# Moving two small steps of DeltaNet to other engines and laying out the matmul tiles at multiples of 2048 bytes

## The chip, the cores and the metric

The kernel runs on one core of a Trainium2 chip. The metric is device time in microseconds (us), as the median of several executions; the kernel before took 515.37 us (three runs, 515.11 to 515.82).

The core has a matrix engine (TensorE, PE in the profile), three elementwise engines (VectorE or DVE, ScalarE or ACT, GpSimd or POOL) and SyncE (SP), which here only issues DMAs. Each engine works through its own instructions in order and waits on semaphores for the others.

## The reference

One layer of a hybrid decoder trunk, for a sequence of 256 tokens and a width of 2048, all in float32:

```
h    = rms_norm(x, norm_w)                    # x: (1, 256, 2048)
proj = h @ w_in                               # 2048 -> 8204 columns
# 4 retention heads, 6 gated DeltaNet heads, 6 MoBA attention heads, 128 wide each;
# each group's output is multiplied by silu of its own gate columns
y    = concat([y_ret, y_gdn, y_moba])         # (1, 256, 2048)
out  = x + y @ w_out
```

The change touches the DeltaNet heads. In the reference they do this in chunks (the kernel takes chunks of 128 tokens):

```
g_cum = cumsum(g)                             # log decay, per head and chunk
decay = exp(where(causal, g_cum[:, None] - g_cum[None, :], -inf))
m     = where(strict, (k_beta @ k.T) * decay, 0)
wu    = triangular_solve(m + I, rhs)          # needs the inverse of a unit lower triangle
qk    = (q @ k.T) * decay
```

## The kernel before

**The projection.** PE does the projection and the output product with weights and activations that are each split into a high and a low float32r part (`w_hi`, `w_lo`; `hT[:, k, 0]` and `hT[:, k, 1]` for x, `yT` likewise for the concatenated head outputs), and adds three products: high by high, high by low, low by high. A weight tile of 128 x 1024 is loaded by DMA into one of 8 buffers `w_raw`; ACT makes its high part by a rounding copy (`high_part`, L474), DVE its low part by a subtraction (`low_part`, L365); both have 4 buffers.

**Units and groups.** PE's main stream is cut into units (`unit(v)`), 8 units to a weight tile, 64 to a group. Tile n is needed from unit 8n on, and PE waits there for its low part (`wait_lo`). Group 0 to 5 are the six DeltaNet sections, in which x is the moving operand and the weights are stationary: a 512-column matmul with `w_hi` (L1510, in a section's last unit L1507) and a 256-column one with `w_lo` (L1511, L1506). Group 6 to 15 are the other heads, with x stationary and the weights moving: three 512-column matmuls per half unit pair (L1532, L1534, L1535), 10 groups x 8 tiles x 12 = 960 matmuls. Group 16 to 19 are the output product, the same three lines with `yT` stationary, 4 x 8 x 12 = 384 matmuls.

**The order of the rest.** Every engine's program walks through the units (`advance(u)`) and places its other work at fixed unit numbers between the parts of the main stream: for ACT the high parts, evacuations of PSUM (L489), first convolution taps (L512); for DVE the low parts and convolutions (L1043); for POOL `add_halves` (L875, L879), which finishes a DeltaNet section from `ev` into `raw`. PE itself inserts the small matmuls of the heads at fixed units. So an engine that is late delays what stands behind it in its own queue, and PE at the next wait.

**DeltaNet, pair by pair.** The six heads are done in three pairs j = 0, 1, 2. Per pair PE spreads the cumulative log decay over rows (`decay_rows`, at unit 130, 166, 228); `decay_clip` on DVE (L1150) takes the row's value minus the column's and its minimum with 0, for the four blocks of the pair, into `dd`; `decay_exp` on ACT (L627) takes the exponential into `ee`; `decay_mask` on DVE (L1155) makes `er`. PE makes the gram matrices (`prepare`, at unit 144, 198, 262), DVE the norms and the scaled lower triangles `mT` (`norms`, `lower`). `inverse_of_pairs` on DVE (L1185, L1188) then makes the inverses of the 2 x 2 diagonal blocks in `gs`: four multiplications of a 32-partition block by a mask, and an addition of a stacked identity. From unit 290 on `solve` doubles the blocks of all heads together, PE and DVE by turns, beginning with `turn(0)`, which transposes `gs`.

**Addresses.** Tiles lie one behind the other in each partition, in the order of the `sb(...)` calls. `w_raw` begins at byte 16,512, `w_hi` at 49,280, `w_lo` at 65,664 and `hT` at 82,048, each at byte 128 modulo 2048. `yT` is the last tile, at 195,392, which is 832 modulo 2048. `home` is a second name for `yT`'s bytes, used before the head outputs are there (for the `gs` of the solve among others).

Of the kernel before, what the change touches and what calls it, by code (L numbers as in the profile page):

```python
# [19 lines left out]
F32 = mybir.dt.float32  # L20
# [5 lines left out]
P = 128  # L26
# [109 lines left out]
def layer(nc, x, norm_w, w_in, conv_w, a_log, dt_bias, ret_norm_w, gdn_norm_w, q_norm_w, k_norm_w, w_out,  # L136
          table, out):
    ctx = ExitStack()
    with ctx:
# [9 lines left out]

        w_raw = sb("w_raw", [P, NRAW, TK * 512])  # L150
        w_hi = sb("w_hi", [P, NSPLIT, TK * 512], F32R)
        w_lo = sb("w_lo", [P, NSPLIT, TK * 512], F32R)
        hT = sb("hT", [P, KC, 2, T], F32R)
        cst = sb("cst", [P, K_COLS])
# [24 lines left out]
        ab = sb("ab", [P, 16, C, GDN])  # L179
        rb = sb("rb", [P, T])  # L180
        wab = sb("wab", [P, KC, QUART])
        bias = sb("bias", [P, 2, GDN])
        sm = sb("sm", [P, 128 + 44 * GDN // 2])

        with nc.sbuf_tensor("home", [P, KC * 2 * T], F32) as home:
            pass
        yT = sb("yT", [P, KC, 2, T], F32R)
# [276 lines left out]
        def _(act):  # L464
# [160 lines left out]
            def decay_exp(j):  # L625
                act.wait_ge(S("clip_done"), 4 * (j + 1))
                act.activation(ee[:, :, :], dd[:, :, :], ACT.Exp).then_inc(S("exp_decay"), 1)  # L627
# [187 lines left out]
            prepare(0, 102, 112, 142)  # L815
            prepare(1, 156, 187, 178)
            prepare(2, 228, 252, 246)
# [17 lines left out]
        def _(pool):  # L835
# [31 lines left out]

            def add_halves(g, s):

                n = 4 * g + s  # L870
                if n < FIRST_EV:
                    return
                pool.wait_ge(S("ev_done"), n + 1)
                raw_free(g, s)
                pool.tensor_tensor(ev[:, n % 2, 0:T], ev[:, n % 2, 0:T], ev[:, n % 2, T:2 * T], ALU.add).then_inc(S("halves"), 1)  # L875
                if n == FIRST_EV:
                    pool.wait_ge(S("rb_done"), 1)
                pool.wait_ge(S("halves"), n + 1 - FIRST_EV)
                pool.tensor_tensor(raw[:, g % 2, s, PAD:], ev[:, n % 2, 0:T], rb[:, :], ALU.mult).then_inc(S("evac"), 1)  # L879

# [43 lines left out]

            def norms(j, u):

                advance(u)
                pool.wait_ge(S("g_nk"), j + 1)
                a, b = scalars_of(j)["rk"][0], scalars_of(j)["nk"][0]
                power(a, b, 4).then_inc(S("g_pow"), 1)  # L930
# [5 lines left out]
            norms(0, 152)  # L936
            norms(1, 208)
            norms(2, 256)
# [18 lines left out]
        def _(dve):  # L957
# [135 lines left out]
            def decay_sums():  # L1093

                dve.wait_ge(S("cum_psum"), 1)
                link(dve.tensor_copy(ab[:, A_GC], mx[1][:, 0:C * GDN].rearrange("p (c h) -> p c h", c=C)))
                link(dve.tensor_scalar(ab[:, A_NGC], ab[:, A_GC], -1.0, None, ALU.mult))
                dve.tensor_tensor(ab[:, A_T2, 0, :], mx[1][:, C * GDN:(C + 1) * GDN], ab[:, A_GC, 0, :], ALU.subtract).then_inc(S("gc_done"), 1)
# [46 lines left out]
            def decay_clip(j):  # L1145

                dve.wait_ge(S("gcb"), j + 1)
                for n in range(4):
                    h, c = n // 2, n % 2
                    dve.tensor_scalar(dd[:, n, :], mx[3][:, n * P:(n + 1) * P], ab[:, A_NGC, c, 2 * j + h:2 * j + h + 1], 0.0,  # L1150
                                      ALU.add, ALU.min).then_inc(S("clip_done"), 1)

# [26 lines left out]
            def inverse_of_pairs(j):  # L1179
# [6 lines left out]
                dve.wait_ge(S("gs_pairs"), 4 * j + 4)  # L1186
# [23 lines left out]
            def turn(l):  # L1210

                dve.wait_ge(S("gs"), GDN // 2 + l)
                dve.transpose(gm[:, :, :].rearrange("p n c -> p (n c)"), gs[:, :, :].rearrange("p n c -> p (n c)")).then_inc(S("gm"), 1)
# [200 lines left out]
            decay_clip(0)  # L1414
# [10 lines left out]
            inverse_of_pairs(0)  # L1425
            advance(160)
            queries(0)
            decay_clip(1)
# [18 lines left out]
            inverse_of_pairs(1)  # L1447
            advance(228)
            queries(1)
            decay_clip(2)  # L1450
# [470 lines left out]
```

## Time and profile before

| | before |
|---|---|
| median of three runs | 515.37 us (515.11 to 515.82) |
| the profiled execution | 515.08 us |
| its span, first to last instruction | 512.9 us |
| PE busy | 507.0 us (99%) |
| DVE busy | 340.6 us (66%) |
| ACT busy | 277.6 us (54%) |
| POOL busy | 144.4 us (28%) |
| granted TensorE clock | 1.0 (2.4 GHz) |
| HBM read, written | 89.00 MB, 2.10 MB |

The profile is that of one execution. Busy time of PE is no measure of its pace: matmuls are pipelined, their ends are modelled, and one that is held up is shown as longer. The distance from one start to the next is what counts. Times in the timeline are counted from the span's start.

### The profile page before, as it was taken

To read this page: it belongs to the slowest core of one execution; us is meant where nothing else is said; L and a number is where in the kernel's file an instruction comes from. 1 tells how busy PE (TensorE), PEld (TensorE's weight loads), DVE (VectorE), ACT (ScalarE), POOL (GpSimd) and SP (SyncE) were. 2 spreads that over 40 slices of the span, in tenths; PEclk is the share of its full clock that TensorE was granted. 3 is DMA by queue.
4 is the path that set the end of the run, shared out by engine and by line. 5 is a ranking of instruction groups with operands and counts; after the bars stand their busy time and mean duration, and the time that the engine had idled before them with its cause. 6 is when DMAs were issued, how large, how long until landed. Compare 5 with 4: busy or idle time off the path is not lost.

```text
span 512.9 us, 8906 instructions
## 1 busy us (share of the span) xinstructions
PE 507.0 (99%) x3454; PEld 425.6 (83%) x3454; DVE 340.6 (66%) x523; ACT 277.6 (54%) x455; POOL 144.4 (28%) x196
## 2 busy tenths in 40 slices
PE   8999999999999999999999999999999999999997
PEld 6888888888888888888888888888888888888885
DVE  5979999989776876564457455655467555646551
ACT  5776665754357676564537354665555456344340
POOL 5764343416131312134054115105010410330000
PEclk9999999999999999999999999999999999999999
DMA  8999646665745465573985696856765547767611
GB/s 278 314 291 251 171 125 165 183 174 152 192 117 135 124 164 146 142 191 70 277 214 140 165 230 166 219 161 179 203 167 164 176 152 226 223 187 227 247 41 41
DMA packets 151532, 92.21 MB, mean 180 GB/s; under 512 B 12515, under 2 KB 140482, under 8 KB 151490
## 3 DMA queue, kind: packets, MB, share of 16 engines
q1 hardware_dynamic: 148000, 89.46, 63.7%
q10 hardware_dynamic: 3490, 2.18, 1.6%
q8 instruction: 27, 0.44, 0.4%
q14 instruction: 15, 0.12, 0.1%
HBM read 89.00 MB, written 2.10 MB: 178 GB/s over the span
## 4 chain that ended last, share of the span: by engine, by line
PE 90%; DVE 5%; SPq 1%; DMA 1%; issue 1%; ACT 0%; ACTq 0%; POOL 0%; DVEq 0%; POOLq 0%
PE pj L1532 20%; PE pj L1535 20%; PE pj L1534 20%; PE pj L1510 11%; PE pj L1511 5%; DVE w_lo L365 2%; DVE big L1043 1%; SPq L422 1%; DMA w_raw<-in_w_in_dram 1%; PE mx L1692 1%; PE mx L1745 1%; PE pj L1588 1%; PE mx L1727 1%; PE pj L1507 1%; PE pj L1605 1%
## 5 line engine op out<-in xcount | busy, mean ns | idle before, releaser
L365 DVE TENSOR_TENSOR w_lo<-w_raw,w_hi 128x1024 fp32r<-128x1024 f32 x160 | 199.9, 1258 | 82.0 <-ACT w_hi L474 81.4
L474 ACT ACTIVATE w_hi<-w_raw 128x1024 fp32r<-128x1024 f32 x158 | 166.4, 1057 | 125.7 <-PE pj L1535 106.8
L1532 PE MATMUL pj<-w_hi,hT 128*128 128x512 f32 x320 | 126.5, 395 | 0.0
L1534 PE MATMUL pj<-w_hi,hT 128*128 128x512 f32 x320 | 126.3, 395 | 0.0
L1535 PE MATMUL pj<-w_lo,hT 128*128 128x512 f32 x320 | 124.8, 390 | 0.0
L1510 PE MATMUL pj<-hT,w_hi 128*128 128x512 f32 x300 | 109.4, 404 | 0.6 <-DVE w_lo L365 0.6
L1511 PE MATMUL pj<-hT,w_lo 128*128 128x256 f32 x300 | 83.8, 279 | 0.0
L1532 PEld LDWEIGHTS pj<-w_hi,hT 128*128 128x128 f32 x320 | 60.1, 188 | 12.2
L1535 PEld LDWEIGHTS pj<-w_lo,hT 128*128 128x128 f32 x320 | 60.1, 188 | 12.1
L1534 PEld LDWEIGHTS pj<-w_hi,hT 128*128 128x128 f32 x320 | 60.2, 188 | 11.5
L1510 PEld LDWEIGHTS pj<-hT,w_hi 128*128 128x128 f32 x300 | 56.3, 188 | 15.3 <-DVE w_lo L365 2.8
L904 POOL COPY mT<-mT 32x128 f32<-32x128 f32 x80 | 38.0, 475 | 78.8 <-DVE mT L1318 74.4
L1511 PEld LDWEIGHTS pj<-hT,w_lo 128*128 128x128 f32 x300 | 56.6, 189 | 0.5
L1532 PE MATMUL pj<-w_hi,yT 128*128 128x512 f32 x128 | 50.8, 397 | 0.0
L1535 PE MATMUL pj<-w_lo,yT 128*128 128x512 f32 x128 | 50.2, 392 | 0.0
L1534 PE MATMUL pj<-w_hi,yT 128*128 128x512 f32 x128 | 49.9, 390 | 0.0
L838 POOL TENSOR_TENSOR sm<-sm,cst 128x4 f32<-128x4 f32 (+2 forms) x12 | 16.2, 1347 | 114.4 <-DVE sm L1370 42.0
L875 POOL TENSOR_TENSOR ev<-ev 128x256 f32<-128x256 f32 x22 | 24.1, 1097 | 76.9 <-ACT ev L489 76.9
L1043 DVE SCALAR_TENSOR_TENSOR big<-raw,pcol,big 128x256 f32<-128x256 f32 x54 | 33.0, 613 | 1.4
L1535 PEld LDWEIGHTS pj<-w_lo,yT 128*128 128x128 f32 x128 | 24.0, 188 | 5.5
L1534 PEld LDWEIGHTS pj<-w_hi,yT 128*128 128x128 f32 x128 | 24.0, 188 | 5.2
L1532 PEld LDWEIGHTS pj<-w_hi,yT 128*128 128x128 f32 x128 | 24.1, 188 | 4.8
(240 smaller groups left out, 531.3 us busy)
## 6 DMA issues: line engine op xcount, KB each, us to landing
w_raw<-in_w_in_dram SPq DMA_DIRECT2D x256, 256.0 KB, 3.5
w_raw<-in_w_out_dram SPq DMA_DIRECT2D x64, 256.0 KB, 3.9
big<-in_x_dram SPq DMA_DIRECT2D x9, 256.0 KB, 4.9
out_dram<-sq ACTq DMA_DIRECT2D x7, 256.0 KB, 5.6
big<-in_x_dram SPq DMA_DIRECT2D x3, 512.0 KB, 7.4
cst<-table_dram SPq DMA_DIRECT2D x1, 682.0 KB, 11.0
kq<-vr SPq DMA_DIRECT2D x32, 16.0 KB, 1.9
big<-in_x_dram SPq DMA_DIRECT2D x2, 128.0 KB, 2.7
```

Source lines behind the costliest of these rows:

```text
L365: eng.tensor_tensor(w_lo[:, n % NSPLIT, :], w_raw[:, n % NRAW, :], w_hi[:, n % NSPLIT, :].bitcast(F32), ALU.subtract).then_inc(S("lo"), 1)
L422: sp.dma_start(dst[:, k:k + UPT // TK], src[:, k:k + UPT // TK]).then_inc(S(f"w_in{n % NRAW}"), 16)
L474: act.activation(w_hi[:, n % NSPLIT, :], w_raw[:, n % NRAW, :], ACT.Copy).then_inc(S("hi_done"), 1)
L838: return pool.tensor_tensor(sm[:, dst:dst + n], sm[:, src:src + n], cst[:, K_POW:K_POW + n], ALU.pow)
L875: pool.tensor_tensor(ev[:, n % 2, 0:T], ev[:, n % 2, 0:T], ev[:, n % 2, T:2 * T], ALU.add).then_inc(S("halves"), 1)
L904: ins = pool.tensor_copy(dst[i:i + QUART, :, a:a + QUART], src[a:a + QUART, :, i:i + QUART])
L1043: ins = dve.scalar_tensor_tensor(dst, raw_of(j, h, i, slice(k, k + T)), tap, dst, ALU.mult, ALU.add)
L1510: pe.matmul(pj[s][:, :], high, hT[:, kc].rearrange("p a t -> p (a t)"), start=first, stop=False)
L1511: ins = pe.matmul(pj[s][:, 0:T], low, hT[:, kc, 0, :], start=False, stop=False)
L1532: ins = pe.matmul(bank[:, :], src[:, kc, 0, tok], hi[:, k, :], start=first, stop=False)
L1534: pe.matmul(bank[:, :], src[:, kc, 1, tok], hi[:, k, :], start=False, stop=False)
L1535: ins = pe.matmul(bank[:, :], src[:, kc, 0, tok], lo[:, k, :], start=False, stop=last)
```

## The change

It has three parts.

1. `decay_clip` is removed from DVE. ACT does its work at the head of `decay_exp`: Relu of (column's value minus row's value), with scale -1 and the column's value as bias, four instructions per pair, and then the exponential with scale -1. With it goes the small DVE operation that kept the negative sums (`A_NGC`). ACT's place for it is 5 units behind PE's `decay_rows` (unit 135, 171, 233) where the exponential alone stood at 142, 178, 246. A wait on `er1` keeps ACT from overwriting `ee` before DVE has read it.
2. `inverse_of_pairs` for the pairs 0 and 1 goes from DVE to POOL, behind unit 166 and unit 228 of POOL's order; each of its steps waits for the one before by a semaphore. Pair 2 stays on DVE. `turn(0)` waits for both.
3. The layout: `ab`, `rb`, `bias` and a pad of 64 bytes come first and `w_raw` begins at byte 18,432 = 9 x 2048; `w_hi`, `w_lo` and `hT` follow as before, and `yT` (with `home`) comes directly behind `hT`. All five begin at byte 0 modulo 2048. The other tiles follow in their old order.

```diff
+        ab = sb("ab", [P, 16, C, GDN])
+        rb = sb("rb", [P, T])
+        bias = sb("bias", [P, 2, GDN])
+        sb("pad", [P, QUART // 2])
         w_raw = sb("w_raw", [P, NRAW, TK * 512])
         w_hi = sb("w_hi", [P, NSPLIT, TK * 512], F32R)
         w_lo = sb("w_lo", [P, NSPLIT, TK * 512], F32R)
         hT = sb("hT", [P, KC, 2, T], F32R)
+        with nc.sbuf_tensor("home", [P, KC * 2 * T], F32) as home:
+            pass
+        yT = sb("yT", [P, KC, 2, T], F32R)
         cst = sb("cst", [P, K_COLS])
...
-        ab = sb("ab", [P, 16, C, GDN])
-        rb = sb("rb", [P, T])
         wab = sb("wab", [P, KC, QUART])
-        bias = sb("bias", [P, 2, GDN])
...
             def decay_exp(j):
+                act.wait_ge(S("gcb"), j + 1)
+                for n in range(4):
+                    h, c = n // 2, n % 2
+                    act.activation(dd[:, n, :], mx[3][:, n * P:(n + 1) * P], ACT.Relu, scale=-1.0,
+                                   bias=ab[:, A_GC, c, 2 * j + h:2 * j + h + 1]).then_inc(S("clip_done"), 1)
+                if j:
+                    act.wait_ge(S("er1"), j)
                 act.wait_ge(S("clip_done"), 4 * (j + 1))
-                act.activation(ee[:, :, :], dd[:, :, :], ACT.Exp).then_inc(S("exp_decay"), 1)
+                act.activation(ee[:, :, :], dd[:, :, :], ACT.Exp, scale=-1.0).then_inc(S("exp_decay"), 1)
...
-            prepare(0, 102, 112, 142)
-            prepare(1, 156, 187, 178)
-            prepare(2, 228, 252, 246)
+            prepare(0, 102, 112, U_ROWS[0] + 5)
+            prepare(1, 156, 187, U_ROWS[1] + 5)
+            prepare(2, 228, 252, U_ROWS[2] + 5)
...
+            def inverse_of_pairs(j):
+
+                pool.wait_ge(S("mt"), 4 * j + 4)
+                pool.wait_ge(S("evac"), scaled_here[0])
+                pool.wait_ge(S("g_pow"), j + 1)
+                mine = slice(4 * j, 4 * j + 4)
+                for a in range(0, P, QUART):
+                    if a:
+                        pool.wait_ge(S("moved"), moved[0])
+                    first = cst[a:a + QUART, K_FIRST_T:K_FIRST_T + QUART].unsqueeze(1).broadcast_to([QUART, 4, QUART])
+                    pool.tensor_tensor(gs[a:a + QUART, mine, :], mT[a:a + QUART, mine, a:a + QUART], first, ALU.mult).then_inc(S("moved"), 1)
+                    moved[0] += 1
+                pool.wait_ge(S("moved"), moved[0])
+                stack = cst[:, K_STACK:K_STACK + QUART].unsqueeze(1).broadcast_to([P, 4, QUART])
+                pool.tensor_tensor(gs[:, mine, :], gs[:, mine, :], stack, ALU.add).then_inc(S("moved"), 1)
+                moved[0] += 1
+                pool.wait_ge(S("moved"), moved[0])
...
             norms(0, 152)
+            advance(166)
+            inverse_of_pairs(0)
             norms(1, 208)
+            advance(228)
+            inverse_of_pairs(1)
...
-                link(dve.tensor_scalar(ab[:, A_NGC], ab[:, A_GC], -1.0, None, ALU.mult))
...
-            def decay_clip(j):
-
-                dve.wait_ge(S("gcb"), j + 1)
-                for n in range(4):
-                    h, c = n // 2, n % 2
-                    dve.tensor_scalar(dd[:, n, :], mx[3][:, n * P:(n + 1) * P], ab[:, A_NGC, c, 2 * j + h:2 * j + h + 1], 0.0,
-                                      ALU.add, ALU.min).then_inc(S("clip_done"), 1)
...
-                dve.wait_ge(S("gs"), GDN // 2 + l)
+                if l == 0:
+                    dve.wait_ge(S("moved"), 10)
+                dve.wait_ge(S("gs"), l + 1)
...
             advance(126)
-            decay_clip(0)
...
             scalars(0)
-            inverse_of_pairs(0)
             advance(160)
             queries(0)
-            decay_clip(1)
...
             advance(222)
-            inverse_of_pairs(1)
             advance(228)
             queries(1)
-            decay_clip(2)
```

## Rows read from the trace of the kernel before

**Rows 1.** The page: busy time, share, instructions by engine; granted clock in 40 slices.
```profile
PE 507.0 (99%) x3454; PEld 425.6 (83%) x3454; DVE 340.6 (66%) x523; ACT 277.6 (54%) x455; POOL 144.4 (28%) x196
...
PEclk9999999999999999999999999999999999999999
```

**Rows 2.** The page: the chain that ended last, shares by engine.
```profile
PE 90%; DVE 5%; SPq 1%; DMA 1%; issue 1%; ACT 0%; ACTq 0%; POOL 0%; DVEq 0%; POOLq 0%
```

**Rows 3.** Windows: stretch, length, then PE, PEld, DVE, ACT, POOL busy (instructions), clock, DMA.
```profile
60.00:124.00 64.00, 63.98 (x368) 55.33 (x366) 61.36 (x141) 37.07 (x73) 24.24 (x23) 1.00 0.62 165
```

**Rows 4.** Timeline of PE, hT stage: start, length, line; 88 steps lie between.
```profile
350.34 0.39 PE L1535 MATMUL pj<-w_lo,hT 128*128 128x512 f32 x1
...
370.28 0.39 PE L1532 MATMUL pj<-w_hi,hT 128*128 128x512 f32 x1
```

**Rows 5.** Timeline of PE, output stage; 240 steps lie between.
```profile
450.54 0.39 PE L1532 MATMUL pj<-w_hi,yT 128*128 128x512 f32 x1
...
505.47 0.39 PE L1532 MATMUL pj<-w_hi,yT 128*128 128x512 f32 x1
```

**Rows 6.** Timeline of PE, a DeltaNet group without waits; five pairs from 60.36 to 62.10.
```profile
60.36 0.40 PE L1510 MATMUL pj<-hT,w_hi 128*128 128x512 f32 x1
60.59 0.28 PE L1511 MATMUL pj<-hT,w_lo 128*128 128x256 f32 x1
60.71 0.39 PE L1510 MATMUL pj<-hT,w_hi 128*128 128x512 f32 x1
...
62.10 0.39 PE L1510 MATMUL pj<-hT,w_hi 128*128 128x512 f32 x1
```

**Rows 7.** Timeline of PE at two tile borders.
```profile
84.36 0.40 PE L1507 MATMUL pj<-hT,w_hi 128*128 128x512 f32 x1
...
85.10 0.28 PE L1511 MATMUL pj<-hT,w_lo 128*128 128x256 f32 x1
...
110.08 0.39 PE L1507 MATMUL pj<-hT,w_hi 128*128 128x512 f32 x1
...
110.76 0.28 PE L1511 MATMUL pj<-hT,w_lo 128*128 128x256 f32 x1
```

**Rows 8.** Timeline of DVE: the subtractions that the two borders of rows 7 wait for.
```profile
83.50 1.22 DVE L365 TENSOR_TENSOR w_lo<-w_raw,w_hi 128x1024 fp32r<-128x1024 f32 x1
...
109.16 1.22 DVE L365 TENSOR_TENSOR w_lo<-w_raw,w_hi 128x1024 fp32r<-128x1024 f32 x1
```

**Rows 9.** Timeline of PE: an earlier border, with its idle time and what ended it.
```profile
58.77 0.50 PE L1510 MATMUL pj<-hT,w_hi 128*128 128x512 f32 x1 [0.26 <-DVE w_lo L365]
```

**Rows 10.** Timeline of DVE around the inverse of pair 0 and the clip of pair 1.
```profile
76.14 1.22 DVE L1185 TENSOR_TENSOR home<-mT,cst 32x128 f32<-32x128 f32 x4
...
77.61 1.22 DVE L365 TENSOR_TENSOR w_lo<-w_raw,w_hi 128x1024 fp32r<-128x1024 f32 x1
...
79.41 1.12 DVE L1150 TENSOR_SCALAR dd<-mx,ab 128x128 f32<-128x128 f32 x4
80.44 1.22 DVE L365 TENSOR_TENSOR w_lo<-w_raw,w_hi 128x1024 fp32r<-128x1024 f32 x1
```

**Rows 11.** ACT: an evacuation and its idle time; four copies; their line's group, mean ns.
```profile
79.04 0.60 ACT L489 ACTIVATE ev<-pj 128x512 f32<-128x512 f32 x1 [1.65 <-PE pj L1507]
...
203.85 1.13 ACT L658 ACTIVATE vr<-mx,sm 128x128 f32<-128x128 f32 x4
...
L658 ACT ACTIVATE vr<-mx,sm 128x128 f32<-128x128 f32 x12 | 3.4, 367 | 1.8 <-PE mx L1711 1.8
```

**Rows 12.** POOL: the group of its copies, mean ns; an add_halves and the idle time before.
```profile
L904 POOL COPY mT<-mT 32x128 f32<-32x128 f32 x80 | 38.0, 475 | 78.8 <-DVE mT L1318 74.4
...
79.72 0.74 POOL L875 TENSOR_TENSOR ev<-ev 128x256 f32<-128x256 f32 x1 [3.60 <-ACT ev L489]
```

**Rows 13.** Groups by line: one of the output stage's three, count 128.
```profile
L1532 PE MATMUL pj<-w_hi,yT 128*128 128x512 f32 x128 | 50.8, 397 | 0.0
```

**Rows 14.** Timeline of DVE: a subtraction while POOL's L879 ran from 86.39 us.
```profile
86.52 1.76 DVE L365 TENSOR_TENSOR w_lo<-w_raw,w_hi 128x1024 fp32r<-128x1024 f32 x1
```

## What I expect, and why

> **What bounds the kernel now.** I read the busy shares first: TensorE (PE) is busy for 507.0 of 512.9 us, VectorE (DVE) for 66%, ScalarE (ACT) for 54%, GpSimd (POOL) for 28%, and the granted clock is 1.0, 2.4 GHz, in every slice [rows 1]. Then the chain that ended last, which is 90% PE [rows 2]. Then the busy times by stage: from 60 us on PE has no idle time to speak of, while DVE is at 61.4 of 64 us up to 124 us, which is where the moved work lies [rows 3]. The reader should see two things. The time is the sum of the distances from one matmul's start to the next; and a matmul is shown as busy also while it is held up, so that waits of PE and a slow pace are both to be looked for in the starts, not in the idle column.
>
> The starts give two findings. The first is **pace**. Where x's parts (hT) are the stationary operand, 88 steps in a row from 350.34 to 370.28 us take 19.94 us, 226.6 ns each [rows 4]. Where the outputs' parts (yT) are stationary, 240 steps from 450.54 to 505.47 us take 54.93 us, 228.9 ns each [rows 5]. Shape, moving tiles, clock and the order of the three matmuls are the same. What differs is the address: the w tiles and hT lie at byte 128 modulo 2048, yT at 832.
>
> The second is **waits of PE for w_lo**. PE needs the low part of w tile n at its unit 8n, and at some of these units the step is too long. An ordinary step is 0.23 us after 512 columns and 0.12 after 256 [rows 6], so 0.46 from an L1507 over the border to the second matmul after it. At four borders the two steps take longer: 0.74 (84.36 to 85.10) and 0.68 us (110.08 to 110.76) [rows 7], and in the same way 0.60 (78.61 to 79.21) and, behind a 256-column matmul, 0.57 instead of 0.35 (107.15 to 107.72). The excess is 0.14 + 0.28 + 0.22 + 0.22 = 0.86 us, about half of it in the step behind the wait. Each time DVE's subtraction (L365) ends just there: 83.50 + 1.22 = 84.72 and 109.16 + 1.22 = 110.38 us [rows 8], and likewise 78.83 and 107.33. So DVE is late by tenths of a microsecond, four times, inside the stretch in which the moved work stands. Three more such waits lie outside its reach: at 51.9 and 58.8 us, before the first clip [rows 9], and at 124.3 us, behind the inverse that stays on DVE.
>
> **The clip.** Four instructions per pair leave DVE, 1.12 us on the clock, of which 1.04 until the next instruction starts [rows 10], three times; a small negation goes too. ACT gets them as Relu from PSUM with a column as bias. No such row exists; the nearest is four Copies from PSUM with a column as scale in 1.13 us [rows 11]. From below it could be DVE's 1.04, from above four times the mean of that line, 0.367 us, without overlap, 1.5 [rows 11]; I take 1.13. The exponential behind it stays as it is, 0.63 us. What is queued behind them on ACT? At pair 1 they start after a high part at 77.4 us and end with the exponential at 79.1, where an evacuation starts at 79.04 after 1.65 us idle [rows 11]; pair 0 falls into an idle stretch of the same length before 62.36 us. At pair 2 they follow the high part that ends at 102.98 and push the tap, the evacuation and the high part behind them back by 1.7 us at first and 0.4 at last. DVE reads that last high part at 111.6 us, 5 us after its end, and this hides it. The new wait on the previous mask (er1) has long been met. On PE's path: 0. If this cover were gone, the price would be the 0.4 us.
>
> **The inverses.** Pairs 0 and 1 take four multiplications and an addition off DVE, the first from 76.14 to 77.61, 1.47 us each [rows 10]. POOL gets them. The bounds for one of its operations are a copy of the same 32x128 shape, 0.475 us, and its two-input operation of twice the size, 0.74 us [rows 12]. Five of these and five waits of 0.08 make 2.8 to 4.1 us; I take 3.2. POOL is idle for 3.60 us before 79.72 [rows 12] and as long before 105.36, right where the change puts them; if they take 4.1, add_halves starts 0.5 us late and the taps behind it have microseconds. PE's side asks for the result at the solve, at 124 us. On PE's path: 0.
>
> **What DVE's earlier work is worth.** Before the border at 78.88 DVE has shed 1.04 + 1.47 us, before 84.77 another 1.04, before 107.38 and 110.42 again 2.5. All four were missed by 0.04 to 0.2 us, and the high parts that the subtractions read are there microseconds earlier, so all four waits go: -0.86 us. What is late next is nothing on DVE until 124.3 us, whose wait of 0.3 us stays, since that chain starts from PE's own matmuls at 112.8. Bounds: 0 if new waits appear, -1.2 if the one at 124.3 goes as well.
>
> **The layout.** w_raw moves from byte 16,512 to 18,432, a shift of 1,920; w_hi, w_lo and hT move with it, so their distances to each other stay as they are. Only yT changes its place relative to them: 832 becomes 0, while they become 0 too. Then the output stage has the same relative addresses that the hT stage has now, and I give it that stage's pace: 3 x 128 matmuls [rows 13] x (228.9 - 226.6) ns = 0.88 us. For the rest I take 0. One row bears on whether a moving operand that runs over a 2048-byte border costs something now: five pairs of a 512-column and a 256-column matmul take 62.10 - 60.36 = 1.74 us, 348 ns each [rows 6]. 512 cycles of 2.4 GHz are 213.3 ns, 768 are 320. If a column takes one cycle, the single matmul has 13.3 ns left over, the pair 28, twice as much, although only one of the pair's two runs over such a border (2048 bytes from byte 128; the other has 1024). Hence the leftover goes with the count of matmuls, not with the border. Bounds for all of the layout: from the loss of the third rival to the gain of the fourth, below.
>
> The Trainium skill, "TensorE: Matmul & The Clock Gate", Part 2, says under the step-by-step of a matmul that PE reads the moving operand and the weights by two independent ports, so that loading the next weights takes no bandwidth from the running matmul. By this the place of yT can't matter, and the sum would be the first half alone. The two paces above speak against it.
>
> **The sum.** -0.86 - 0.88 = -1.74 us. Against the profiled execution's own 515.08 us (span 512.9 and 2.2 around it) that is 513.34; the median of the runs shown lies 0.29 above that execution, so 515.37 - 1.74 = **513.6 us**.
>
> **Rivals.** First, yT's slower pace comes from its stage and not from its address. For it: no matmul in the trace has the new address. Then only DVE's share is left: 514.5. Second, DVE's gain is eaten by POOL. The row for it: a subtraction that ran beside a POOL operation took 1.76 instead of 1.22 us [rows 14]. Price: POOL's new work, 2 x 3.2 us, could hold DVE for as long, against 6.2 us shed; the waits stay and only the layout counts: 514.5. Against it: the four misses are at most 0.2 us each. The rule in the Trainium skill, "SBUF — State Buffer", section "Who interferes with whom", that a DVE operation with two SBUF inputs and a POOL operation that reads SBUF block each other for a whole instruction, is this rival in its strongest form; the 0.54 us of that row agree with it in kind.
>
> Third, and **slower**: byte 128 is itself a good place and 0 a bad one, like 832. It decides if the absolute address counts and not the distance. Then 960 matmuls of the hT stage and some 640 of the DeltaNet groups go to yT's pace: 1600 x 2.3 ns = +3.7, minus 0.86: 518.2. Against it: stationary blocks at 128, 640, 1152 and 1664 all run at one pace. Fourth, the 13.3 ns beyond the columns are a matter of alignment as a whole and vanish: up to some 2100 matmuls x 13.3 ns = 28 us, hence down to 486; a part of it is as possible. Against it: the pairs above.
>
> **Chances.** Forecast 0.62 (513.6, within 0.6); first rival 0.15; second 0.09; slower rival 0.07; fourth 0.07. The range 512.9 to 515.1 holds the forecast and the first two rivals with their bounds. A difference under 0.2%, 1.03 us, can hardly be told from none. Faster by more, below 514.34: nearly all of the forecast, a quarter of the first two and the fourth: 0.71. Slower: the third and a rest, 0.08. Within: 0.21.
>
> **What would show it.** In the changed kernel the steps of the output stage should be 226.6 ns, as in the hT stage, which should not move. The four borders should show 0.23 (0.12) us, and the subtractions there should end a microsecond or more ahead; the wait before the solve should stay. ACT should show four Relus of about 0.37 us in its idle stretches at 61, 77.5 and 103 us, POOL five operations twice, before add_halves. A hT stage at another pace than 226.6 would make the forecast wrong at once, by 2.1 us for each 1% of it; so would waits at other tile borders before 124 us.

## The result, and the profile after

The changed kernel takes 512.12 us (median of six runs, 511.85 to 512.78) where the kernel before, beside it, takes 515.15 us (six runs, 514.79 to 515.82). The ratio is 0.9941, 95% interval 0.9928 to 0.9954: 3.0 us less, 2.4 to 3.7. Forecast were 1.74 us. The profiled execution took 511.85 us, its span is 510.1. Between the two profiled executions 2.87 us went from the span, and a further 0.4 us from the time around it, which comes up again below.

The page after: busy times, and the chain that ended last, shares by engine. [Rows 1] and [rows 2] answer to them.

```profile
PE 504.8 (99%) x3454; PEld 425.6 (83%) x3454; DVE 336.1 (66%) x500; ACT 280.6 (55%) x467; POOL 151.0 (30%) x206
...
PE 99%; POOL 0%; DVE 0%; DVEq 0%; issue 0%; POOLq 0%
```

The chain is what to look at: of the 5% of DVE and the 1% each of SP's queue and DMA nothing is left. To find where the 2.87 us of the span went, the starts of the same matmuls are set side by side in both traces:

| matmul of PE | before, us | after, us | difference | gained in the stretch |
|---|---|---|---|---|
| last 512-column step of the first group | 30.46 | 30.45 | 0.00 | 0.00 |
| start of the tile of [rows 9] | 58.77 | 57.68 | -1.09 | **-1.09** |
| last tile border ahead of the solve | 124.26 | 122.39 | -1.87 | **-0.78** |
| first step of group 6 (hT stationary) | 172.77 | 170.66 | -2.11 | -0.24 |
| first step of group 16 (yT stationary) | 416.78 | 414.67 | -2.11 | 0.00 |
| end of the last matmul | 509.07 | 506.21 | -2.87 | **-0.77** |

Two of the three parts in bold were forecast. PE's timeline after, first three steps each at the two borders of [rows 7], then the ends of 88 steps of the hT stage and of 240 steps of the output stage, which answer to [rows 4, 5]:

```profile
83.19 0.40 PE L1528 MATMUL pj<-hT,w_hi 128*128 128x512 f32 x1
83.42 0.40 PE L1531 MATMUL pj<-hT,w_hi 128*128 128x512 f32 x1
83.66 0.28 PE L1532 MATMUL pj<-hT,w_lo 128*128 128x256 f32 x1
...
108.42 0.40 PE L1528 MATMUL pj<-hT,w_hi 128*128 128x512 f32 x1
108.65 0.39 PE L1531 MATMUL pj<-hT,w_hi 128*128 128x512 f32 x1
108.89 0.28 PE L1532 MATMUL pj<-hT,w_lo 128*128 128x256 f32 x1
...
348.23 0.39 PE L1556 MATMUL pj<-w_lo,hT 128*128 128x512 f32 x1
...
368.18 0.39 PE L1553 MATMUL pj<-w_hi,hT 128*128 128x512 f32 x1
...
448.25 0.39 PE L1553 MATMUL pj<-w_hi,yT 128*128 128x512 f32 x1
...
502.64 0.39 PE L1553 MATMUL pj<-w_hi,yT 128*128 128x512 f32 x1
```

Each border takes 0.47 us in two steps, as an ordinary one does [rows 6], where before it took 0.74 and 0.68 [rows 7]. The hT stage keeps its pace (19.95 us for 88 steps, 226.7 ns). The output stage has it too: 54.39 us for 240 steps, 226.6 ns, where before it took 228.9 [rows 5].

The part that was not forecast lies ahead of 58 us. ACT's timeline around 30 us, kernel before, then after:

```profile
28.56 1.06 ACT L474 ACTIVATE w_hi<-w_raw 128x1024 fp32r<-128x1024 f32 x1 [0.52 <-DMA w_raw<-in_w_in_dram]
30.35 1.06 ACT L474 ACTIVATE w_hi<-w_raw 128x1024 fp32r<-128x1024 f32 x1 [0.73 <-DMA w_raw<-in_w_in_dram]
32.13 1.06 ACT L474 ACTIVATE w_hi<-w_raw 128x1024 fp32r<-128x1024 f32 x1 [0.72 <-DMA w_raw<-in_w_in_dram]
33.10 1.07 ACT L489 ACTIVATE ev<-pj 128x512 f32<-128x512 f32 x2
```
```profile
26.96 3.90 ACT L475 ACTIVATE w_hi<-w_raw 128x1024 fp32r<-128x1024 f32 x4
31.69 1.09 ACT L490 ACTIVATE ev<-pj 128x512 f32<-128x512 f32 x2 [0.83 <-PE pj L1618]
```

Before, three high parts each wait 0.5 to 0.7 us for their weight tile to land, and the first evacuation, queued behind them on ACT, begins at 33.10 us. After, four high parts run in a row, and the evacuation, at 31.69 us, waits for PE. The chain of waits of the kernel before, cut to 24 to 34 us, says the same (start, length, what):

```profile
24.18 2.45 SPq L422
...
26.67 5.45 DMA w_raw<-in_w_in_dram
...
32.13 1.06 ACT w_hi L474
33.19 0.49 ACT ev L489
...
33.78 0.44 DVE ev L1023
```

A DMA set the end. From that evacuation on DVE works through its queue almost without a pause (the chain has one of 1.28 us, at 37.58) until the wait of [rows 9] at 58.77 us, which was thus the landing of one weight tile, passed on for 26 us.

After, the wait at 51.9 us is gone. The one at 58.8 is smaller and not gone: its two steps, from 57.34 over 57.68 to 58.01 us, take 0.67 us, which is 0.21 over an ordinary 0.46, where they took 0.98 before. DVE's subtraction for this tile ends at 57.62 us, just ahead of the second step.

```profile
57.34 0.39 PE L1528 MATMUL pj<-hT,w_hi 128*128 128x512 f32 x1
57.68 0.50 PE L1531 MATMUL pj<-hT,w_hi 128*128 128x512 f32 x1
```

### The profile page after: what moved, and what is told of

Same layout as the page of the kernel before. It is cut to its first block, busy times and chain, and to the rows that moved or that the text cites. A ratio compares the mean times of both kernels' runs of the same rounds, so it can differ in the third digit from the quotient of the medians.

```text
span 510.1 us, 8910 instructions
## 1 busy us (share of the span) xinstructions
PE 504.8 (99%) x3454; PEld 425.6 (83%) x3454; DVE 336.1 (66%) x500; ACT 280.6 (55%) x467; POOL 151.0 (30%) x206
## 4 chain that ended last, share of the span: by engine, by line
PE 99%; POOL 0%; DVE 0%; DVEq 0%; issue 0%; POOLq 0%
PE pj L1553 20%; PE pj L1556 20%; PE pj L1555 20%; PE pj L1531 14%; PE pj L1532 7%; PE pj L1609 3%; PE pj L1618 2%; PE mx L1713 1%; PE pj L1528 1%; PE mx L1580 1%; PE mx L1766 1%; PE mx L1748 1%; PE pj L1626 1%; PE mx L1824 1%; PE mx L1889 1%; PE pj L1527 1%
## 5 line engine op out<-in xcount | busy, mean ns | idle before, releaser
L366 DVE TENSOR_TENSOR w_lo<-w_raw,w_hi 128x1024 fp32r<-128x1024 f32 x160 | 200.2, 1259 | 81.5 <-ACT w_hi L475 80.8
```

The costliest lines, as they stand in the source:

```text
L366: eng.tensor_tensor(w_lo[:, n % NSPLIT, :], w_raw[:, n % NRAW, :], w_hi[:, n % NSPLIT, :].bitcast(F32), ALU.subtract).then_inc(S("lo"), 1)
```

## The experiments

Times are medians; "before" is the kernel before beside the run (514.9 to 515.1 us). Behind the time stands the ratio to it with its 95% interval, and a gain in microseconds beside a ratio is worked out from the ratio, not from the medians. The early part is read in two numbers: the start of the step at 30.46 us, which lies anywhere between 30.18 and 31.09 us in the fourteen profiled executions, and the start of the tile at 58.77 us.

### Each half alone

**Layout alone**: the kernel before with the changed order of tiles.

```
+        ab = sb("ab", [P, 16, C, GDN])
+        rb = sb("rb", [P, T])
+        bias = sb("bias", [P, 2, GDN])
+        sb("pad", [P, QUART // 2])
         w_raw = sb("w_raw", [P, NRAW, TK * 512])
...
         hT = sb("hT", [P, KC, 2, T], F32R)
+        with nc.sbuf_tensor("home", [P, KC * 2 * T], F32) as home:
+            pass
+        yT = sb("yT", [P, KC, 2, T], F32R)
```

> The kernel before with the changed kernel's order of tiles (weights' tiles, hT and yT at byte 0 modulo 2048) and nothing else: clip and inverses stay on VectorE. Theory A (the early 1.10 us comes from the addresses, by loads that land sooner between 10 and 40 us): the start of the unit at 58.77 us comes 1.0 to 1.1 us earlier, the waits for w_lo at 78.9, 84.8, 107.4 and 110.4 us are still there, the output stage loses 0.77 us, and the time is 1.9 us under the kernel before (513.3 where that takes 515.2). Theory B (the early 1.10 us comes from the work that left VectorE, or from an order on ScalarE): the unit starts at 58.8 us as before, only the output stage is shorter, and the time is 0.8 us under the kernel before (514.4). Theory C (the early loads just differ from run to run): between these, and the packets of 1024 bytes from 14 to 24 us take anything from 46 to 60 ns, whatever the layout.

513.67 us; ratio 0.9968 (0.9956 to 0.9981), 1.65 us where 1.9 were expected. In the profiled execution (513.04 us) PE goes from the step at 30.46 to the tile at 58.77 in 1.09 us less than before, loses nothing and gains nothing from there to 124 us, and gains 0.76 us in the output stage. Theory A, and B is out: the early gain belongs to the addresses. The four waits are still there.

**Engines alone**: the changed kernel with the tiles back where they were (the edit above, backwards).

> The changed kernel's clip on ScalarE and inverses on GpSimd with the tiles where the kernel before has them. Theory A (early gain from the addresses): the unit at 58.77 us starts where it did, within 0.2 us; from there to 148 us the kernel gains 1.05 us (0.77 where the clip's and inverses' steps left VectorE, 0.28 in the solve), the output stage keeps its 228.9 ns a step, and the time is 1.0 us under the kernel before (514.1 where that takes 515.2). Theory B (early gain from the engines' part): 1.1 us are gone by the 128th unit, and the time is 2.1 us under (513.0).

513.77 us; 0.9979 (0.9970 to 0.9988), 1.08 us. In the profiled execution -0.91 us between the tile at 58.77 and 124.26 us, nothing in the output stage. The tile at 58.77 us starts at 58.63, as theory A has it, behind three waits of ACT for `w_raw`.

### Which address the loads care about

**128 bytes more ahead of all the large tiles**, in the changed kernel:

```
-        sb("pad", [P, QUART // 2])
+        sb("pad", [P, QUART // 2 + 32])
```

> The changed kernel with 128 more bytes ahead of the weights' tiles: w_raw, w_hi, w_lo, hT and yT all stand at byte 128 modulo 2048, so their distances stay 0 modulo 2048 while none is at 0. Theory A1 (what counts for TensorE is the distance of the two operands, and for the early loads the byte of the destination modulo 512): the output stage keeps its 226.7 ns a step, the early 1.10 us are lost, and the time is 513.2 where the changed kernel takes 512.1. Theory A2 (the early gain has nothing to do with byte 0 modulo 512): the time stays 512.1. Theory D (TensorE wants byte 0 itself, not the distance): hT's and yT's steps are longer than 226.7 ns, by 2.2 ns each in the 1,536 steps of these stages, some 3 us more.

513.17 us; 0.9961 (0.9949 to 0.9972), against 0.9941 for the changed kernel: 1.0 us lost. In the profiled execution (513.20 us) it is 1.35 us, of which 0.57 lie ahead of the tile at 58.77 us (58.25 where the changed kernel has 57.68) and 0.80 in the solve, where no part of the change is shown to be the cause (below). The output stage keeps 226.7 ns a step (-0.77 us), so theory D is out: PE doesn't ask for byte 0 (the stages have 960 and 384 steps, 1,344 and not 1,536). ACT's timeline has the waits for the loads again:

```profile
29.84 1.06 ACT L475 ACTIVATE w_hi<-w_raw 128x1024 fp32r<-128x1024 f32 x1 [0.68 <-DMA w_raw<-in_w_in_dram]
31.64 1.06 ACT L475 ACTIVATE w_hi<-w_raw 128x1024 fp32r<-128x1024 f32 x1 [0.73 <-DMA w_raw<-in_w_in_dram]
32.60 1.07 ACT L490 ACTIVATE ev<-pj 128x512 f32<-128x512 f32 x2
```

**w_raw alone at byte 0**, everything behind it at 128:

```
         w_raw = sb("w_raw", [P, NRAW, TK * 512])
+        sb("gap", [P, 32])
         w_hi = sb("w_hi", [P, NSPLIT, TK * 512], F32R)
```

> The changed kernel with 128 bytes of padding between w_raw and w_hi: w_raw, into which the weights' loads go, stays at byte 0 modulo 2048, and w_hi, w_lo, hT, yT and all behind them stand at 128, as in the run with 128 bytes ahead of w_raw. Theory A1 (it is the destination of the weights' loads): packets of 1,024 bytes between 14 and 24 us take 46 to 49 ns, ScalarE never waits for w_raw between 28 and 33 us, and the time is that of the changed kernel, 512.1. If it is where the loads of x, of the table or of the small weights go, or where the engines write: 51 to 60 ns, the waits of 0.5 to 0.7 us are back, and 513.2.

512.71 us (511.79 to 513.06); 0.9950 (0.9937 to 0.9962). The profiled execution, 511.79 us, agrees with the changed kernel's in every stretch within 0.05 us. One short wait for a load is left, 0.24 us, and PE's wait is the later one. So it is `w_raw`, the destination of the weights' loads, and none of the other tiles.

```profile
30.15 1.06 ACT L476 ACTIVATE w_hi<-w_raw 128x1024 fp32r<-128x1024 f32 x1 [0.24 <-DMA w_raw<-in_w_in_dram]
31.68 1.08 ACT L491 ACTIVATE ev<-pj 128x512 f32<-128x512 f32 x2 [0.47 <-PE pj L1619]
```

**128 bytes ahead of w_raw in the kernel before**, which brings it to 256 modulo 512 and changes no distance:

```
+        sb("gap", [P, 32])
         w_raw = sb("w_raw", [P, NRAW, TK * 512])
```

> The kernel before with one edit: 128 bytes of padding ahead of w_raw, which goes from byte 128 to 256 modulo 512; all tiles move with it, so distances stay. If the early 1.1 us are the loads into w_raw, and a destination at a multiple of 256 bytes is enough: packets of 1,024 bytes from 14 to 24 us at 46 to 49 ns, no 0.5 to 0.7 us waits of ScalarE for w_raw, the unit at 58.77 us starts 1.09 us earlier against the start of the first weights' step, and the time is 1.1 to 1.4 us under the kernel before (513.6 to 513.9 where that takes 515.0), with 228.9 ns still in the output stage. If only byte 0 modulo 512 would do, or if the engines' new work is needed: 515.0.

514.33 us; 0.9987 (0.9978 to 0.9996): 0.67 us, about half of what was expected. In the profiled execution (514.61 us) one sees where the rest went. From the step at 30.46 to the tile at 58.77 it is 1.08 us quicker than before, in full; but its step at 30.46 us starts 0.64 us late, and PE, no longer held up at 58.77 us, carries that along. ACT's evacuation waits for PE (0.53 us), and the output stage is unchanged. Whether the other executions are late in the same way no trace shows.

```profile
30.74 1.06 ACT L475 ACTIVATE w_hi<-w_raw 128x1024 fp32r<-128x1024 f32 x1 [0.18 <-DMA w_raw<-in_w_in_dram]
32.33 1.09 ACT L490 ACTIVATE ev<-pj 128x512 f32<-128x512 f32 x2 [0.53 <-PE pj L1598]
```

The late start is no late load: ACT gets the first weights at 4.98 us, before at 5.02. What is longer is PE's own steps. The four matmuls at 5.29 us start 0.21 us apart, before 0.11 (kernel before, then this one):

```profile
5.02 0.63 ACT L480 ACTIVATE w_hi<-w_raw 128x512 fp32r<-128x512 f32 x1 [1.86 <-DMA w_raw<-in_w_in_dram]
5.10 0.60 PE L1566 MATMUL pj<-cst 128*128 128x128 f32 x4
```
```profile
4.98 0.63 ACT L481 ACTIVATE w_hi<-w_raw 128x512 fp32r<-128x512 f32 x1 [1.82 <-DMA w_raw<-in_w_in_dram]
5.29 1.06 PE L1567 MATMUL pj<-cst 128*128 128x128 f32 x4
```

The trace's record of the granted clock begins at 7.51 us in this run and at 4.88 us in the kernel before, at 1.0 (2.4 GHz) in both, and with that the steps fall to 0.11 us; PE works from 1.3 us on in both. For the time ahead of it no level is recorded, but steps of twice the length are what the lower level, 1.2 GHz, would make. In other runs a load is late: with the engines alone (step at 31.02 us) ACT waits 0.53 us for `w_raw` ahead of 6.58 us, where the kernel before has no such wait.

Two lines sum up the early part. With `w_raw` at 0 or 256 modulo 512 the tile at 58.77 us starts 27.2 us behind PE's step at 30.46 us: 57.68 - 30.45 after, 57.68 - 30.44 with `w_raw` alone at 0, 58.33 - 31.09 here. With `w_raw` at 128 it starts 25.64 to 25.68 us behind ACT's first evacuation, which follows the late load: 58.77 - 33.10 before, 58.63 - 32.99, 58.25 - 32.60, and 58.84 - 33.16 in the run with 64 bytes ahead of yT, below. In the first case PE's own start decides, in the second the load.

The loads themselves, from the trace's view of the DMA between 14 and 24 us (packets, MB, rate), kernel before, after, 128 bytes more, and w_raw alone at 0:

```profile
DMA packets 4698, 3.05 MB, mean 305 GB/s; under 512 B 2485, under 2 KB 4345, under 8 KB 4697
```
```profile
DMA packets 5276, 3.42 MB, mean 342 GB/s; under 512 B 2527, under 2 KB 4892, under 8 KB 5275
```
```profile
DMA packets 4673, 3.09 MB, mean 309 GB/s; under 512 B 2434, under 2 KB 4313, under 8 KB 4672
```
```profile
DMA packets 5237, 3.42 MB, mean 342 GB/s; under 512 B 2529, under 2 KB 4857, under 8 KB 5236
```

The packets of 1,024 bytes in that stretch, counted from the fourteen traces (1,697 to 1,859 in each), have two means and none between: 55.4 to 56.1 ns in the five kernels with `w_raw` at 64 or 128 modulo 512, 46.0 to 48.1 ns in the nine with 0 or 256. From 100 to 200 us, where DMA moves 148 GB/s, packets of 512 bytes take 30.9 ns before and 31.1 after: there the address costs nothing that can be seen. The Trainium skill, "DMA: Bandwidth & Descriptors", section "How a descriptor splits into AXI transactions", says that a descriptor is cut into transactions of 256 bytes that start at multiples of 256, and that one which starts elsewhere begins at the boundary below and pays for the unused bytes. The border at 256 bytes agrees with the runs. By that rule 1,024 bytes from byte 128 would be 36 beats of 32 bytes instead of 32, 12% more, an estimate; measured were 56.0 against 47.5 ns, 18%, and the page speaks of bytes fetched, while here it was the destination that moved. From byte 64 it would be 34 beats by the same estimate, 6%; measured were 55.5 ns, as much as from 128.

### Which address TensorE cares about

**yT alone at 832**, in the changed kernel:

```
+        sb("gap", [P, 208])
         with nc.sbuf_tensor("home", [P, KC * 2 * T], F32) as home:
```

> The changed kernel with 832 bytes of padding ahead of yT, which then stands at byte 832 modulo 2048 as in the kernel before; w_raw, w_hi, w_lo and hT stay at 0 (the small tiles behind yT move by 832 bytes too). If the address of yT against that of the weights makes the output stage's pace: its steps go from 226.7 back to 228.9 ns, and the time is 0.8 us over the changed kernel (512.9 where that takes 512.1), with the first 450 us unchanged. If the pace came from elsewhere: 512.1 and 226.7 ns. If the early loads depend on where the small tiles stand and not on w_raw: a further 1 us is lost before 60 us (514.0).

514.98 us; 0.9999 (0.9989 to 1.0009): the whole gain is gone, where 0.8 us were expected. The early part is as in the changed kernel (packets at 46.2 ns, 1.08 us gained from 30.46 to 58.77 us, behind a start that is 0.60 us late). But the output stage is 2.4 us longer than in the changed kernel: 56.00 us for 240 steps, 233.3 ns, not 228.9.

```profile
449.70 0.40 PE L1554 MATMUL pj<-w_hi,yT 128*128 128x512 f32 x1
...
505.70 0.40 PE L1554 MATMUL pj<-w_hi,yT 128*128 128x512 f32 x1
```

That was the run that mended the rule. In the kernel before yT stood at 832 and the weights at 128, 704 apart; here they are 832 apart. It is the distance that counts, and another distance has another price.

**Other distances**, three kernels that move the tiles and nothing else. The edit shown is the first one's, the others differ from it in the sizes. The first has all weights' tiles at 256 modulo 512, hT 64 and yT 128 bytes further; the second at 64, with 256 and 448; the third at 0, with 32 and 96.

```
-        sb("pad", [P, QUART // 2])
+        sb("pad", [P, QUART // 2 + 64])
...
+        sb("gap1", [P, 16])
         hT = sb("hT", [P, KC, 2, T], F32R)
+        sb("gap2", [P, 16])
         with nc.sbuf_tensor("home", [P, KC * 2 * T], F32) as home:
```

> A look at other residues, no candidate: the changed kernel with w_raw, w_hi and w_lo at byte 256 modulo 512, hT 64 bytes further (modulo 2048) and yT 128 bytes further. Loads: if destinations want 256 bytes, packets of 1,024 bytes from 14 to 24 us take 46 to 49 ns; if they want 512 bytes, 51 to 60 ns. TensorE: at distance 0 a step takes 226.7 ns, at 704 it took 228.9, at 832 233.4. If the pace goes by the distance modulo 512, distances of 64 and 128 give more than 226.7 and at most some 240 ns; 960 steps on hT from 173 to 417 us and 384 on yT would add up to 6 and 2.5 us (up to 521). If only distances over 256 cost, 226.7 in both stages.

520.15 us (two runs). Loads at 47.2 ns: a multiple of 256 bytes is enough. On hT 233.3 ns a step (88 steps in 20.53 us, below), on yT 232.4, so the hT stage (173 to 417 us) alone is 5.3 us longer than the changed kernel's.

```profile
352.34 0.39 PE L1558 MATMUL pj<-w_lo,hT 128*128 128x512 f32 x1
...
372.87 0.40 PE L1555 MATMUL pj<-w_hi,hT 128*128 128x512 f32 x1
```

> A look at other residues: the changed kernel with w_raw, w_hi and w_lo at byte 64 modulo 512, hT at a distance of 256 and yT at 448 bytes (modulo 2048). If loads want a multiple of 256: packets of 1,024 bytes from 14 to 24 us at 51 to 60 ns and ScalarE's waits back. If the pace goes by the distance modulo 256: 226.7 ns on hT (256 as 0), 228.9 on yT (448 as 704, both 192). If it goes modulo 512: hT dearer than 226.7, by up to 7 ns. Time some 514 by the first.

513.28 us (one run). Loads at 55.5 ns, ACT's waits of 0.5 and 0.7 us back, 226.7 ns on hT and 228.9 on yT (240 steps in 54.93 us), all four as the rules modulo 256 have them.

```profile
449.10 0.39 PE L1555 MATMUL pj<-w_hi,yT 128*128 128x512 f32 x1
...
504.03 0.39 PE L1555 MATMUL pj<-w_hi,yT 128*128 128x512 f32 x1
```

> A look at other residues: the changed kernel with w_raw, w_hi and w_lo at byte 0, hT at a distance of 32 and yT at 96 bytes. Known: 0 gives 226.7 ns a step, 64 gives 233.4, 128 gives 232.4. If 0 is the least, 32 lies between 226.7 and 234 and 96 near 233; time 515 to 521 then. If 226.7 were not the least, the place to see it is a distance just off 0: under 226.7 on hT and a time under 512.

519.74 us (one run). 233.3 ns at 32 and 234.3 at 96: neither is cheaper than 0.

**64 bytes ahead of yT in the kernel before**:

```
+        sb("gap", [P, 16])
         with nc.sbuf_tensor("home", [P, KC * 2 * T], F32) as home:
```

> The kernel before with one edit: 64 bytes of padding ahead of yT, whose first byte goes from 704 to 768 behind the weights' (modulo 2048); nothing else moves. If TensorE's pace goes by the distance modulo 256 bytes (0: 226.7 ns a step, 64: 233.4, 128: 232.4, 192, as 704 is: 228.9): steps on yT take 226.7 ns, the output stage is 384 x 2.2 = 0.85 us shorter, all earlier stages stay, and the time is 0.8 us under the kernel before (514.2 where that takes 515.0). If only a distance of 0 modulo 512 or 2048 helps: a pace of 228.9 or more, and no gain or a loss of up to 2.6 us.

514.33 us; 0.9984 (0.9976 to 0.9993), 0.82 us. In the profiled execution the output stage is 0.76 us shorter, and its steps are those of the hT stage: 54.40 us for 240.

```profile
450.60 0.39 PE L1533 MATMUL pj<-w_hi,yT 128*128 128x512 f32 x1
...
505.00 0.39 PE L1533 MATMUL pj<-w_hi,yT 128*128 128x512 f32 x1
```

Mean steps of the three matmuls in all these runs, over the 88 steps of [rows 4] on hT and the 240 of [rows 5] on yT, by the distance of the stationary tile (hT or yT) from the weights, which are the moving operand:

| distance | modulo 256 | ns a step | seen on |
|---|---|---|---|
| 0, 256, 768 | 0 | 226.7 | hT and yT |
| 32 | 32 | 233.3 | hT |
| 64, 832 | 64 | 233.3 | hT, yT |
| 96 | 96 | 234.3 | yT |
| 128 | 128 | 232.4 | yT |
| 448, 704 | 192 | 228.9 | yT |

64 and 832 agree, and so do 448 and 704, and 0, 256 and 768: on these rows the pace goes by the distance modulo 256 bytes, whatever the address itself. 32, 96 and 128 were each seen in one stage of one kernel. In the DeltaNet groups, where hT moves and the weights stand, a pair of matmuls [rows 6] takes a median of 347 to 351 ns in all fourteen traces: there no price of this size is seen. What inside PE makes it so no run shows. The Trainium skill, "TensorE: Matmul & The Clock Gate", Part 2, has two independent read ports, by which one would expect that the place of one operand against the other doesn't matter; the measurement decides against that for these float32r matmuls.

### Clip or inverses

**Inverses back on VectorE**, the clip on ScalarE; DVE's old wait and count go with them:

```
             scalars(0)
+            inverse_of_pairs(0)
...
             advance(222)
+            inverse_of_pairs(1)
```

> The changed kernel with all inverses back on VectorE; layout and ScalarE's clip stay. In the kernel before a pair's four clips hold VectorE for 1.05 us and its five inverse steps for 1.54 us. Theory A (the four waits for w_lo are only 0.1 us late each, so either step alone is enough to end them wherever it stands ahead): the w_lo that ends the wait at 78.9 us stands behind the inverse of pair 0 and ahead of the next clip, so that wait stays (0.2 us with the longer step behind it), the three others vanish, and the time is 0.2 us over the changed kernel (512.3 where that takes 512.1). Theory B (each part carries half of the gain of 62 to 124 us): 0.4 us over (512.5). If the clip does nothing for the path: 0.8 us over (512.9).

512.50 us (511.88 to 512.75); 0.9949 (0.9936 to 0.9963).

**Clip back on VectorE**, the inverses on GpSimd:

```
             advance(126)
+            decay_clip(0)
...
             queries(0)
+            decay_clip(1)
...
             queries(1)
+            decay_clip(2)
```

> The changed kernel with the clips back on VectorE; layout and GpSimd's inverses stay. Theory A (either step alone ends the waits behind it): all four waits vanish, the stretch of the units from 62 to 124 us is as in the changed kernel within 0.1 us, and the clip on ScalarE was worth nothing there: 512.1. Theory B (half each): 0.4 us over the changed kernel (512.5). Where the clip of pair 0 counts, which stands before 62 us: the unit that starts at 57.7 us in the changed kernel is later by up to 1.05 us, and the time up to 513.1.

512.25 us (512.05 to 512.57); 0.9947 (0.9935 to 0.9960). Over the four borders, from the unit at 78.88 to that at 115.73 us, PE gains 0.77 us with the clip moved alone, 0.78 with the inverses alone, 0.78 with both. Either is enough: the waits were 0.1 to 0.3 us deep, and either part takes a microsecond or more off DVE ahead of them. For the inverses that was expected. For the clip the first wait was expected to stay, as the inverse of pair 0 still stands ahead of it; it went as well: the clip of pair 0, 1.05 us from 65.1 us on in the kernel before, is also ahead of it in DVE's queue, and the subtraction now ends at 77.61 us, where PE gets there at 78.5. Both executions started 0.4 to 0.5 us later than the changed kernel's profiled one and lose 0.17 us between 61 and 73 us, in many steps that are a few ns longer and without a wait that the trace shows; that 0.17 us stays unexplained.

## Why the prediction was right and wrong

**The step that failed** is "Three more such waits lie outside its reach: at 51.9 and 58.8 us, before the first clip", and with it "For the rest I take 0" on the layout. [Rows 9] was read by its releaser, DVE, and since the change took nothing from DVE before 58 us, the wait was put aside. One step further back on the chain stood the load: the share of 1% for DMA and for SP's queue in [rows 2] is that place. The layout moves the destination of every weight load from 128 to 0 modulo 256, no term of the sum asked what a DMA makes of that, and the wait at 51.9 us went and the one at 58.8 fell from 0.52 to 0.21 us. Measured: -1.09 us between 30.46 us and there, shown by layout alone (-1.09 without any work moved), by 128 bytes more (ACT's waits for the loads are back, and the tile is 0.57 us later) and by w_raw alone at 0 (whole again). The range ended at 512.9, because no case in it reached ahead of the first clip.

**A smaller term that was held fixed** is the time around the span, "span 512.9 and 2.2 around it". It is 2.1 to 2.2 us in every execution of the kernel before beside the runs and of the three kernels in which only tiles move, and 1.7 to 1.9 us in every execution of all the others, in which ScalarE has the clip or GpSimd the inverses; either is enough. That is some 0.4 us of the 3.0. What makes it no run shows.

**The four waits**, forecast -0.86: -0.78 in the changed kernel from 58.77 to 124.26 us, -0.91 with the engines alone. Right in place and size. That both edits were needed for it was never claimed, but they were costed together; each alone does it.

**The wait at 124.3 us**, forecast to stay, stays:

```profile
122.01 0.40 PE L1528 MATMUL pj<-hT,w_hi 128*128 128x512 f32 x1
122.39 0.50 PE L1531 MATMUL pj<-hT,w_hi 128*128 128x512 f32 x1
```

**The output stage**, forecast 384 x 2.3 = -0.88: -0.77, with the pace as forecast. By groups of 96 steps it is 0.14, 0.19, 0.21 and 0.22 us, where 96 steps at the full difference of 2.2 ns make 0.21: in the first group other matmuls of PE stand between the steps, and the second loses 0.02 in its first steps. The reason given, that equal distances make equal paces, was right; that the numbers 832 and 0 were compared, and not 704 and 0, did no harm here, and would have by 1.6 us in the kernel with yT at 832.

**The solve**: -0.24 us that no step had. It is also -0.36 with the layout alone and -0.24 with the engines alone, +0.56 with 128 bytes more, where PE shows one wait of 0.61 us that nothing in the trace releases, and +0.22 with 64 bytes ahead of yT. Waits of a few tenths come and go there from execution to execution, and no part of the change is shown to cause them.

**ScalarE and GpSimd.** Their timelines after, both at pair 0:

```profile
59.80 1.13 ACT L630 ACTIVATE dd<-mx,ab 128x128 f32<-128x128 f32 x4
60.96 0.63 ACT L635 ACTIVATE ee<-dd 128x512 f32<-128x512 f32 x1
```
```profile
75.84 3.18 POOL L946 TENSOR_TENSOR home<-mT,cst 32x128 f32<-32x128 f32 x4
79.10 1.32 POOL L950 TENSOR_TENSOR home<-home,cst 128x128 f32<-128x128 f32 x1
80.50 0.80 POOL L885 TENSOR_TENSOR ev<-ev 128x256 f32<-128x256 f32 x1
```

The four Relus take the 1.13 us that were taken from four copies [rows 11]. The inverse takes 4.6 us on POOL (75.84 to 80.42), more than the upper bound of 4.1 from [rows 12]. Two of its five operations take 1.3 to 1.4 us, the others 0.5, and the long two are those that begin while DVE's subtraction [rows 8] runs (75.69 to 76.89 and 78.62 to 80.10 us): each ends 0.3 us behind it, at 77.21 and 80.42. At pair 1, and in the other kernels with this step, it is the same. So the second rival's mechanism is real, but it holds POOL more than DVE: the 160 subtractions take 200.2 us together, 199.9 before. The inverse is off the path, as costed. DVE is busy for 57.98 of the 64 us of [rows 3], 61.36 before:

```profile
60.00:124.00 64.00, 64.00 (x450) 55.80 (x450) 57.98 (x120) 40.90 (x83) 31.41 (x33) 1.00 0.62 164
```

**The rivals.** The pace by the stage and not by the address: out, by 64 bytes ahead of yT. POOL's work eating DVE's gain: out, by the engines alone, where the four waits are gone. Absolute byte 0 as a bad place: out, by 128 bytes more, which leaves PE's paces as they were. The 13.3 ns beyond the columns as alignment: out as far as tried; they stay at every one of the six distances modulo 256, and 0 is the least of them.

**What the parts add.** By their ratios, engines alone 1.08 us, 64 bytes ahead of yT 0.82 and 128 bytes ahead of w_raw 0.67 come to 2.6 of the 3.0 us; with intervals of about 0.45 each the missing 0.4 is not clear of noise. A late start of PE, which the kernel before hides behind its load and the one with 128 bytes ahead of w_raw shows in its profiled execution, could account for it; that it does so in the other executions is not shown.

## What to carry to other kernels

A wait is put down to the engine that released it last; before setting it aside as out of a change's reach, follow the chain back until it leaves the engines, here over DVE and ACT to a load. When tiles are moved, ask two questions of each: does a DMA write it (its first byte modulo 256), and which tile does TensorE read beside it (their distance modulo 256); two paddings of 64 and 128 bytes (0.82 and 0.67 us, each alone) and the moved work (1.08) were worth about the same within their intervals. And an engine that is late by tenths of a microsecond needs one of two reliefs, not both.

## What had not been expected of the hardware

- Float32r matmuls of 128 x 128 by 512 run at 226.7 ns a step when stationary and moving tile are 0 modulo 256 bytes apart, and at up to 234.3 ns, 3.4% more, at other distances; the absolute address makes no difference (0, 64, 128 and 256 were tried).
- Loads from HBM into tiles that start at 64 or 128 modulo 256 moved 303 to 311 GB/s between 14 and 24 us, into tiles at 0 modulo 256 339 to 357; at 148 GB/s, in packets of 512 bytes, there is no difference (30.9 and 31.1 ns).
- PE's step at 30.46 us starts anywhere in a range of 0.9 us (30.18 to 31.09) in these profiled executions. In one of the late ones a load came late, in another PE's steps were twice as long until the granted clock was 2.4 GHz; the record of that begins between 4.26 and 7.51 us in the fourteen traces. A kernel with a later bound hides a late start; the one without shows it in its time.
- A GpSimd operation on two SBUF tiles that began while VectorE's subtraction of two SBUF tiles ran took 1.3 to 1.4 us instead of 0.5, and ended 0.3 us behind it.
